# Latent attention laid out over eight banks, scores three heads ahead

**Profiler page.** The page is one execution under the profiler, slowest core; times in us unless marked ns, Lnnn a source line. Parts: engine busy times, 40 slices in busy tenths (PEclk is TensorE's granted clock), DMA queues, the critical chain, the costliest instruction groups (busy, mean ns, idle before and its releaser), DMA issues.

```text
span 2143.0 us, 28893 instructions
## 1 busy us (share of the span) xinstructions
PE 2055.5 (96%) x12296; PEld 1790.3 (84%) x12296; DVE 1328.3 (62%) x1300; ACT 921.0 (43%) x862; POOL 74.6 (3%) x49
## 2 busy tenths in 40 slices
PE   8999999998999879999999999989998999999998
PEld 7988888797887758887988888879987887998997
DVE  6765766788666547567656666665444456765444
ACT  5444433385333443333345433344344445554333
POOL 0000000100001000001000000010002000001000
PEclk9999999999999999999999999999999999999999
DMA  8443655445543414454535455525546454343542
GB/s 320 158 167 148 216 196 192 138 166 203 205 175 141 160 57 176 181 196 158 207 127 196 165 185 195 192 89 191 201 176 194 147 151 153 123 158 129 195 177 98
DMA packets 32373, 364.34 MB, mean 170 GB/s; under 512 B 3677, under 2 KB 3938, under 8 KB 10130
## 3 DMA queue, kind: packets, MB, share of 16 engines
q1 hardware_dynamic: 28146, 347.49, 44.1%
q0 software_dynamic: 4128, 15.39, 3.0%
HBM read 361.77 MB, written 1.10 MB: 169 GB/s over the span
## 4 chain that ended last, share of the span: by engine, by line
PE 83%; DVE 9%; ACT 5%; DMA 1%; issue 1%; SPq 0%; DVEq 0%; ACTq 0%
PE acc L884 26%; PE bank L832 9%; PE bank L834 9%; PE bank L833 9%; PE bank L1374 8%; PE bank L1376 4%; PE bank L871 3%; PE bank L873 3%; PE bank L872 3%; DVE h L2320 2%; ACT w_hi L1677 1%; DVE w_lo L2237 1%; DMA raw<-slabs_in 1%; PE bank L1513 1%; PE bank L1549 1%
## 5 line engine op out<-in xcount | busy, mean ns | idle before, releaser
L832 PE MATMUL bank<-ht_both,w_hi 128*128 128x256 f32 x1568 | 441.2, 281 | 0.1
L834 PE MATMUL bank<-ht_both,w_lo 128*128 128x256 f32 x1568 | 438.7, 280 | 0.0
L833 PE MATMUL bank<-ht_both,w_hi 128*128 128x256 f32 x1568 | 438.2, 279 | 0.0
L2237 DVE TENSOR_TENSOR w_lo<-raw,w_hi 128x4096 fp32r<-128x4096 f32 (+4 forms) x83 | 310.2, 3737 | 120.8 <-ACT w_hi L1677 120.7
L1665 ACT ACTIVATE w_hi<-raw 128x2048 fp32r<-128x2048 f32 x166 | 309.3, 1910 | 142.7 <-PE bank L834 138.8
L1677 ACT ACTIVATE w_hi<-raw 128x4096 fp32r<-128x4096 f32 (+4 forms) x91 | 283.5, 3115 | 182.1 <-PE bank L1376 156.7
L832 PEld LDWEIGHTS bank<-ht_both,w_hi 128*128 128x128 f32 x1568 | 295.2, 188 | 4.1 <-issue 3.0
L833 PEld LDWEIGHTS bank<-ht_both,w_hi 128*128 128x128 f32 x1568 | 295.2, 188 | 1.5 <-issue 0.5
L834 PEld LDWEIGHTS bank<-ht_both,w_lo 128*128 128x128 f32 x1568 | 295.5, 188 | 0.0
L2232 DVE TENSOR_TENSOR w_lo<-raw,w_hi 128x2048 fp32r<-128x2048 f32 x102 | 229.2, 2288 | 104.3 <-ACT w_hi L1665 104.2
L1374 PE MATMUL bank<-ht_both,w_hi 128*128 128x512 f32 x768 | 269.1, 393 | 0.0
(11 more groups left out here) (389 smaller groups left out, 3259.4 us busy)
## 6 DMA issues: line engine op xcount, KB each, us to landing
raw<-slabs_in SPq DMA_DIRECT2D x147, 2048.0 KB, 7.7
raw<-slabs_in SPq DMA_DIRECT2D x23, 1024.0 KB, 6.7
raw<-slabs_in SPq DMA_DIRECT2D x12, 512.0 KB, 10.9
g_tab<-gains_in POOLq DMA_DIRECT2D x11, 512.0 KB, 4.4
a_bias<-bias_rows POOLq DMA_DIRECT2D x8, 576.0 KB, 7.5
b_tab<-gains_in POOLq DMA_DIRECT2D x8, 512.0 KB, 5.2
raw<-slabs_in SPq DMA_DIRECT2D x2, 1152.0 KB, 5.7
raw<-slabs_in SPq DMA_DIRECT2D x1, 1280.0 KB, 5.6
```

Of the source, the lines that this page charges most:

```text
L832: nc.tensor.matmul(o, whi, xhi, start=first, stop=False)
L833: nc.tensor.matmul(o, whi, xlo, start=False, stop=False)
L834: return nc.tensor.matmul(o, wlo, xhi, start=False, stop=last)
L2237: nc.vector.tensor_tensor(w_lo[ring][:, 0:w], raw[ring][:, 0:w], w_hi[slot][:, 0:w].bitcast(F32), ALU.subtract).then_inc(lo_ready, 1)
```

**Timings so far.**

- median of 3 runs: 2145.84 us
- profiled execution, its own time: 2145.01 us
- its span in the trace: 2143.0 us
- mean granted TensorE clock: 0.987
- TensorE busy: 2055.5 us, 96%
- VectorE busy: 1328.3 us, 62%
- ScalarE busy: 921.0 us, 43%
- chain of waits, share of TensorE: 83%

**Task.**

```python
def mla_mixer(x, positions, w_in, q_norm_g, kv_norm_g, w_uq, w_ukv, w_o):
    # 8 heads, 128 plain + 64 rotary dims, latent ranks 384 (q) and 256 (kv)
    c_q, c_kv, k_pe = jnp.split(x @ w_in, [384, 384 + 256], axis=-1)
    q = (rms_norm(c_q, q_norm_g) @ w_uq).reshape(B, S, 8, 192)
    q = concatenate([q[..., :128], rope(q[..., 128:], positions)], -1) * 192 ** -0.5
    kv = (rms_norm(c_kv, kv_norm_g) @ w_ukv).reshape(B, S, 8, 256)
    k_nope, v = kv[..., :128], kv[..., 128:]
    k = concatenate([k_nope, broadcast(rope(k_pe))], -1)
    s = where(causal, einsum('bqhd,bkhd->bhqk', q, k), -inf)
    return einsum('bhqk,bkhd->bqhd', softmax(s), v).reshape(B, S, 1024) @ w_o
```

**Change tried.** The stage's PSUM products are given fixed banks over all eight, where all but the transposes of the next norm had rotated through four. The projections put all products with high weights first and those with low weights last. The remaining query projections stand at the start of the heads, and all value projections ahead of them. Scores run three heads ahead of the value products (one before), over three probability buffers (two before); the transposes run one head ahead. Eight clock-keeping products (two each in heads 4 to 7) are gone. The splits of the slabs that fall among the heads are done by halves at fixed places.

```diff
-        m_p = [sb(f"m_p{i}", [P, 384], F32, ar) for i in range(2)]
+        m_p = [sb(f"m_p{i}", [P, 384], F32, ar) for i in range(3)]
...
+                        take("mv", t, i, slot=(5, 0, 6, 7)[2 * i + t])
                 for hd in range(MLA_H):
-                    if hd + 1 < MLA_H:
-                        take("ms", hd + 1)
-                    for key in BESIDE_M.get(hd, []):
-                        take(*key)
-                    take("mt", hd)
+                    take("ms", hd, slot=1 + hd % 2)
+                    take("mt", hd, slot=4 + hd % 2)
                     if hd % 2 == 0:
-                        take("mo", hd // 2)
+                        take("mo", hd // 2, slot=hd // 2 % 2 * 3)
...
+                def pair_high(key, x, first):
+                    g, kn, kstep, i0, offsets = COLUMNS[key]
+                    if first:
                         wait_free(*key)
+                    for j, off in enumerate(offsets):
+                        for k in range(kn):
+                            a = k * kstep + off
+                            nc.tensor.matmul(psum(*key)[:, j * S:(j + 1) * S], w_hi[g % 2][:, a:a + P],
+                                             x[:, i0 + k, :], start=first and j == 0 and k == 0, stop=False)
+                def pair_low(key):
+                    g, kn, kstep, i0, offsets = COLUMNS[key]
+                    for j, off in enumerate(offsets):
+                        for k in range(kn):
+                            a = k * kstep + off
+                            m = nc.tensor.matmul(psum(*key)[:, j * S:(j + 1) * S], w_lo[g % RING][:, a:a + P],
+                                                 m_chi[:, i0 + k, :], start=False, stop=j == 1 and k == kn - 1)
+                    m.then_inc(bank_full[ticket[key][0]], 1)
...
                 pe.wait_ge(c_lo, 1)
-                beside("qn", 0)
+                for i in range(2):
+                    pair_high(("qn", i), m_clo, False)
                 pe.wait_ge(c_ready, 4)
                 transposed(("kr",), [lambda t: m_kp[:, t, :]])
                 latent_chunks(2)
-                beside("qn", 1)
-                key = ("rot", 0)
-                wait_free(*key)
-                pe.wait_ge(*read("kr"))
-                nc.tensor.matmul(psum(*key)[:, 0:S], cst[:, C_RT:C_RT + P], m_x[:, 0, :], start=True, stop=True)\
-                    .then_inc(bank_full[ticket[key][0]], 1)
-                beside("qr", 0)
-                beside("rot", 1)
+                pair_high(("qr", 0), m_chi, True)
+                pair_high(("qr", 0), m_clo, False)
+                need(g0 + 2)
+                for key in (("qn", 0), ("qn", 1), ("qr", 0)):
+                    pair_low(key)
+                rotation(0)
+                pe.wait_ge(hi_ready, g0 + 4)
+                pe.wait_ge(c_hi, 2)
+                for i in range(2):
+                    pair_high(("kn", i), m_chi, True)
                 pe.wait_ge(c_lo, 2)
+                for i in range(2):
+                    pair_high(("kn", i), m_clo, False)
+                rotation(1)
+                for i in range(2, 4):
+                    pair_high(("kn", i), m_chi, True)
+                    pair_high(("kn", i), m_clo, False)
+                for i in range(2):
+                    for t in range(TT):
+                        values_high(t, i)
                 need(g0 + 3)
                 for i in range(4):
-                    up_pair(("kn", i), g0 + 3, (i * 256, i * 256 + P), 2, 2048, m_chi, m_clo, 3)
+                    pair_low(("kn", i))
+                for i in range(2):
+                    for t in range(TT):
+                        values_low(t, i)
                 pe.wait_ge(qr_done, 2)
...
-                score(0)
-                for t in range(TT):
-                    beside("mv", t, 0)
-                for hd in range(MLA_H):
-                    if hd + 1 < MLA_H:
-                        score(hd + 1)
-                    for key in BESIDE_M.get(hd, []):
-                        beside(*key)
+                def rows_transposed(hd):
                     key = ("mt", hd)
-                    if hd >= 4:
-                        keep_clock(key, 2)
-                    else:
-                        wait_free(*key)
+                    wait_free(*key)
                     pe.wait_ge(m_prob, hd + 1)
                     for i in range(3):
                         m = nc.tensor.transpose(psum(*key)[:, i * P:(i + 1) * P],
-                                                m_p[hd % 2][:, i * P:(i + 1) * P], ident)
+                                                m_p[hd % 3][:, i * P:(i + 1) * P], ident)
                     m.then_inc(bank_full[ticket[key][0]], 1)
+                def rows_values(hd):
                     if hd % 2 == 0:
                         wait_free("mo", hd // 2)
                     if hd % 4 == 0:
@@ -1348,6 +1399,23 @@
                                          start=False, stop=True)
                     if hd % 2 == 1:
                         m.then_inc(bank_full[ticket["mo", hd // 2][0]], 1)
+                score(0)
+                score(1)
+                need(g0 + 4)
+                pair_whole(("qr", 1))
+                rows_transposed(0)
+                score(2)
+                rotation(2)
+                pair_whole(("qn", 2))
+                for hd in range(MLA_H):
+                    if hd + 3 < MLA_H:
+                        score(hd + 3)
+                    if hd == 0:
+                        pair_whole(("qn", 3))
+                    if hd + 1 < MLA_H:
+                        rows_transposed(hd + 1)
+                    rows_values(hd)
...
-
+                    pair_copied("kn", i)
...
+                for t in range(TT):
+                    copy_bank(("mv", t, 0), m_v[:, t, 0:512])
                 exps(0)
                 for t in range(TT):
-                    beside("mv", t, 0)
+                    copy_bank(("mv", t, 1), m_v[:, t, 512:1024])
+                exps(1)
+                split_half(0)
+                pair_copied("qr", 1)
                 for hd in range(MLA_H):
-                    for key in BESIDE_M.get(hd, []):
-                        beside(*key)
-                    if hd + 1 < MLA_H:
-                        exps(hd + 1)
                     copy_bank(("mt", hd), m_pt[hd % 2][:, :], 384)
-                    if hd >= 4:
-                        split_half(hd % 2)
-                    if hd % 2 == 1:
-                        key = ("mo", hd // 2)
-                        act.wait_ge(*full(*key))
-                        nc.scalar.activation(mo_hi[hd // 4][:, hd % 4 - 1:hd % 4 + 1, :], pair(psum(*key)), ACT.Copy)\
-                            .then_inc(mo_hi_ready, 1)
+                    if hd in (3, 5, 7):
+                        heads_hi((hd - 3) // 2)
+                    if hd + 2 < MLA_H:
+                        exps(hd + 2)
+                    if hd == 0:
+                        pair_copied("qn", 2)
+                        split_half(1)
+                        pair_copied("qn", 3)
+                    if hd in (3, 4):
+                        split_half(hd - 3)
+                heads_hi(3)
...
                 for t in range(TT):
-                    beside("mv", t, 0)
+                    copy_bank(("mv", t, 1), m_v[:, t, 512:1024])
+                exps(1)
+                split_half(0)
+                pair_copied("qr", 1)
                 for hd in range(MLA_H):
-                    for key in BESIDE_M.get(hd, []):
-                        beside(*key)
-                    if hd + 1 < MLA_H:
-                        exps(hd + 1)
                     copy_bank(("mt", hd), m_pt[hd % 2][:, :], 384)
-                    if hd >= 4:
-                        split_half(hd % 2)
-                    if hd % 2 == 1:
-                        key = ("mo", hd // 2)
-                        act.wait_ge(*full(*key))
-                        nc.scalar.activation(mo_hi[hd // 4][:, hd % 4 - 1:hd % 4 + 1, :], pair(psum(*key)), ACT.Copy)\
-                            .then_inc(mo_hi_ready, 1)
+                    if hd in (3, 5, 7):
+                        heads_hi((hd - 3) // 2)
+                    if hd + 2 < MLA_H:
+                        exps(hd + 2)
+                    if hd == 0:
+                        pair_copied("qn", 2)
+                        split_half(1)
+                        pair_copied("qn", 3)
+                    if hd in (3, 4):
+                        split_half(hd - 3)
+                heads_hi(3)
...
+                for i in range(2):
+                    nc.vector.memset(m_kr[64 - 64 * i:P - 64 * i, i, :], 0.0)
                 for t in range(TT):
                     latent_normed(t, 0)
                 latent_chunks(0)
                 latent_chunks(1)
-                split_one()
+                key_row(0)
+                latent_normed(0, 1)
                 latents_lo(0)
-                for t in range(TT):
```

(196 more changed lines are left out.)

68 lines of the change are left out of this document (14 added, 54 removed).

**Forecast.** TensorE, busy in 96% of the span, bounds the kernel. Heads 13.5 us and projections 2.5 make 16, less one for new waits: 2131 us, 2124 to 2139 in eight cases of ten.

**After the run.** The edit saved 1.1% of the run time.

| | before | after |
|---|---|---|
| median of 4 runs each | 2145.61 us | 2119.95 us (2119.22 to 2122.49) |
| profiled span | 2143.0 us | 2118.2 us |

The ratio is 0.9887 (95% interval 0.9875 to 0.9898): 25.7 us faster, where 14.8 had been forecast, and outside the forecast range. (The diff above prints ScalarE's part of the heads twice; the change holds it once.) The page of after shows nearly nothing of it; these are its span, TensorE's busy time (before: 2055.5 us) and the chain of waits by engine.

The account below looks back on a forecast made before the run.

Parts of the forecast that it names:

- TensorE bounds the kernel, and its idle time in this stretch is the reserve: Latent attention: TensorE, busy in 96% of the span, idles 14.39 us in the heads and 5.10 in the projections.
- The projections give 2.5 us, half their idle time, as VectorE is loaded there: Projections, 712 to 740 us: TensorE starts on high weights early, saving 2.5 of 5.10 us; VectorE's load stays 20.15 of 28.
- Eight clock-keeping products of 0.43 us give 3.4 us by going: Heads: the only matrix work removed is eight clock-keeping products, at 0.43 us each some 3.4 us.
- The clock gives 3 us in the heads and takes 1 back: Heads: granted clock of 0.94, worth at most 3.5 us, counted as 3; perhaps 1 lost behind the new exposure.
- Waiting for the copies of the transposed probabilities ends: Heads: the value product's eight waits for ScalarE's copy, 7.2 us, vanish as copies hide behind a score and other transposes.
- New exposure at the tail of 5 us and at the start of 1: Heads: mo_hi, mo_lo, then masking, exponentials and normalization without scores to fill leave about 5 us; the start costs about 1.
- Sum of the heads 13.5 us: Heads: 14.4 us idle, 3.4 dummies and 3 clock, less 7 exposed, is about 13.5 us gained.
- VectorE and ScalarE might stall each other in every head: Heads, strongest way to a slower time: cross waits idle TensorE more and its clock falls, about 2152 us; slower 0.03.
- the microsecond discounted without a row: Whole sum: one of the 16 us from heads and projections is discounted for new waits.

**Why the prediction was right in direction and too small.**

**What made the kernel faster.** Chiefly the third head by which the scores run ahead of the value products. With everything of the change in place but the scores two heads ahead of the value products instead of three, the kernel took 2134.60 us instead of 2119.95: 14.65 of the 25.7 us. In the traces the heads (from the first score to the output projection) then take 51.7 us instead of 37.1; before the change they took 58.9, of which 5.6 were value projections that have since moved. The 14.65 are what is lost when that third head alone is taken back. With products that compute nothing in its waits the kernel with two heads of lead took 2129.11 us, so against the best kernel with two heads that was run the third gives about 9 us. VectorE masks head n+1 before it normalizes head n. With two heads of lead the score of n+1 stands directly ahead of the transposes of n, so in five heads the transposes wait 2.0 us for masking and normalization in a row. With three it stands a whole round earlier. A further 3.7 us of waiting came from the start of the heads, where the missing score no longer covered ScalarE's copies of the query projections. Second is the order of the projections, high weights first: with their old order put back alone, the kernel took 2127.04 us, and the trace shows 3.7 us of it in that stretch, TensorE idle for 3.6 us instead of 0.35.

Not shown is what the fixed places over eight PSUM banks are worth: no run takes them back. Before, TensorE waited 3.6 us for the bank that VectorE's read into the heads' low part had to free; these waits are gone, and the prediction does not name them.

**Half of what the third head gives is clock.** The granted clock has two levels, 2.4 GHz and 1.2 GHz (1.00 and 0.50 in the rows), and here it fell in or behind stretches with many waits. With two heads of lead it averaged 0.77 in the heads, and the same products were busy 36.2 us instead of 27.9, 8.3 more. Filling those waits with products that compute nothing brought the clock to 0.96 and took 7.0 us off the busy time of the rest. The Trainium skill says of this, in "TensorE: Matmul & The Clock Gate", under "What's actually happening", that the low clock is the resting state and activity releases the high one; the traces agree, as far as filling waits restored it. The same section has the moment of a switch vary from run to run. The traces agree with that too: the same projections took 27.76 us at 0.94 in one execution and 26.35 at 1.00 in another. In the change as a whole the clock is a smaller part: by the mean clocks of the three stretches before, and the one low stretch after, at most some 5.7 of the 25 us.

**Point by point.**

- *TensorE bounds the kernel, and its idle time in this stretch is the reserve.* Right: 19.5 us idle became 9.6, and nothing behind the stage moved (1321.05 and 1320.98 us).
- *The projections give 2.5 us, half their idle time, as VectorE is loaded there.* This step failed by most: 7.3 us, once the 5.6 us of value projections that moved in are taken off. VectorE's load did not limit, since 4.75 of the 5.10 idle us went. With the old order put back, TensorE idles while VectorE makes a low slab; behind products with high weights the same work is hidden. The forecast took nothing but idle time here. It had read the clock's share, at most 1.7 us, and left it out of the sum; the old order once ran at 1.00 of the clock with 1.3 us less of busy time. So a part of the 7.3 us is chance between executions. The value projections now fill the wait of 1.1 us for the keys' copies ahead of the first score.
- *Eight clock-keeping products of 0.43 us give 3.4 us by going.* Wrong twice. One float32 product is two instructions, so a piece "0.86 x2" of the chain is one product and the eight took 6.9 us. And they were no cost: they filled waits for the softmax. Taken out alone they made the kernel slower, 2148.93 against 2145.84 us, and the heads ran at 0.84 of the clock instead of 0.94. That the new order let them go cheaply is borne out in one place: five such products in its one long wait brought about 1.0 us.
- *The clock gives 3 us in the heads and takes 1 back.* About right in the heads: 0.94 of 58.9 us before cost at most 3.5 us, and at least 1.1 are still lost after. What was missed is that the same products became 8.2 us less busy in the stage, 4.2 of it in the heads, 2.5 in the projections and 1.5 in the output projection. At most 5.7 of that are clock. By an estimate the rest goes with the waits, as the last product ahead of each counts as busy to its end, 0.16 us more than within a row, and 16 waits went. The output projection, at 0.93 before and 1.00 after, wasn't in the sum at all.
- *Waiting for the copies of the transposed probabilities ends.* Right: 7.2 us over eight waits became none.
- *New exposure at the tail of 5 us and at the start of 1.* Right in both places: 5.1 us ahead of head 6's transposes and 1.6 us for the values' copy at the start. Two more waits for the softmax, 2.6 us together, were not foreseen. The path was told incompletely: the heads' high part (mo_hi), which their low part (mo_lo) waits for, stands behind two late slab halves of 1.80 us in ScalarE's queue. The microsecond of clock behind it is there as well: with the wait filled, the stretch behind it took 3.26 us instead of 4.29.
- *Sum of the heads 13.5 us.* Its terms, 14.4 idle, 3.4 products, 3 clock, less 7, make 13.8. Measured 16.2, as 5.1 of idle time, 6.9 of products and 4.2 of less busy time in the rest. The forecast had 8.4 of idle time, so it was too high there and too low in the products: that the sum came near is partly luck.
- *VectorE and ScalarE might stall each other in every head.* That didn't happen with three heads of lead. With two, the mechanism was there, and the price was not: TensorE idled 15.6 us in the heads (14.4 before the change) and the clock fell to 0.77, yet the kernel took 2134.60 us and not 2152.

The difference of the two sums is accounted for: projections 4.8, heads 2.7, output projection 1.5 and the microsecond discounted without a row make 10.0 us on top of 15, and the stage is 24.9 us shorter in the traces. What stays open is how the 8.2 us of less busy time divide between clock and waits, and whether the old order of the projections costs more than the 3.7 us seen in its stretch, as the 7.1 us in its time suggest.

**What to carry to other kernels.**

Count how far a producer runs ahead in the order of the engine that consumes it: if that engine serves head n+1 before it finishes head n, one head of lead is used up by the order itself, and the next one is where the waiting ends. Here the lead did the same without the third buffer (2121.34 against 2119.95 us, a difference within the spread of the runs). When waits on TensorE are priced, price the stretch behind them too, at both levels of the clock; and before a filler product is booked as a cost, see whether it stands inside a wait.

**What was not expected of the hardware.**

A float32 product of 512 columns is two matmul instructions in the trace and 0.86 us in the chain, while a product of 512 columns of the rounded type (fp32r) is one, every 0.23 us. The Trainium skill, "FP8 and Floating Point Precision", under "TensorE Precision Notes", puts true float32 at four passes through the array; the trace agrees, as 0.86 is nearly four times 0.23.

The low clock cost as much as the added waits did: two heads of lead instead of three brought 6.3 us more of waiting and 8.3 us more of busy time, of which 7.0 went again when the waits were filled. And with the same order and the same waits, the granted clock between 720 and 725 us of the kernel before was 0.66, where the kernel without clock-keeping products, alike up to the first score, had 1.00 through the whole stretch:

```profile
720.00:725.00 5.00, 4.39 (x25) 4.39 (x26) 2.14 (x10) 3.92 (x4) 0.00 (x0) 0.66 0.21 88
```
